# Two experts per gather and scatter, and overflow numbers fetched ahead, in the mixture-of-experts stage of a two-layer encoder step

## The edit

- An expert pair shares one gather of 128 full rows (64 of each expert), one scatter, one down step and one table product with all 128 columns; the row buffers hold two pairs where they held four experts. Both parts of the down weights of a pair are reloaded when the pair's down step has ended.
- The stores to `hbuf` are issued by SyncE, each as soon as its rows are evacuated, where ScalarE issued them all. A one-element exponential is put ahead of the evacuation.
- The overflow jobs' weights are loaded as gate and up of both experts, then down of both, where each expert's 3 MB came in one piece.
- The first job's numbers are asked for after pair 1 and its rows are gathered after pair 4. The next job's numbers and rows are asked for ahead of the scatter of the job at hand, once the job's own rows have been transposed; the numbers that the scatter uses are copied first (`IDXS`).
- The second half of the columns of the result is read back by SyncE, the first by ScalarE, where ScalarE read both.

```diff
-        xselT = [take(512) for _ in range(2)]
         at_rows = at[0]
         htok = take(3 * D).rearrange("p (i d) -> p i d", i=3)
-        xsel = [cut(at_rows + n * 512, 512) for n in range(NROW)]
-        ysel = [take(512) for _ in range(NROW)]
+        xsel = [cut(at_rows + n * D, D) for n in range(2)]
+        xselT = [cut(at_rows + 2 * D, D), take(D)]
+        ysel = [take(D) for _ in range(2)]
         hsil, hid, hidT = ([take(P) for _ in range(2)] for _ in range(3))
...
+        def hrows(layer):
+            return hbuf[layer].rearrange("(t h) d -> t (h d)", h=2)
+        def rows_back(eng, layer, h):
+            zr = zbuf[layer].rearrange("(r t h) d -> t r h d", r=2, h=2)
+            for i, n in enumerate(TOK):
+                eng.dma_start(zin[0:n, i, :, h * 512:(h + 1) * 512], zr[i * P:i * P + n, :, h, :])\
+                    .then_inc(s[f"z_in{h}"], 16)
...
                     gate_up_dma(e, layer)
                     down_dma(e, layer)
-                for e in range(NSLOT, NE):
-                    sp.wait_ge(s["gu_mm"], layer * NE + e - NSLOT + 1)
-                    gate_up_dma(e, layer)
-                    sp.wait_ge(s["dn_mm"], layer * NE + e - NSLOT + 1)
-                    down_dma(e, layer)
+                for i, n in enumerate(TOK):
+                    sp.wait_ge(s["ht_evac"], 6 * layer + 2 * i + 2)
+                    sp.dma_start(hrows(layer)[i * P:i * P + n, :], htok[0:n, i, :]).then_inc(s["hbuf_out"], 16)
+                for e in range(NE - NSLOT):
+                    sp.wait_ge(s["gu_mm"], layer * NE + e + 1)
+                    gate_up_dma(e + NSLOT, layer)
+                    if e % 2:
+                        sp.wait_ge(s["dn_mm"], layer * NPAIR + e // 2 + 1)
+                        for e2 in (e - 1, e):
+                            down_dma(e2 + NSLOT, layer)
+                sp.wait_ge(s["dn_mm"], layer * NPAIR + (NE - NSLOT) // 2 + 1)
+                down_dma(NE - 1, layer)
                 sp.wait_ge(s["jobs_ready"], layer + 1)
                 np_, before = further(sp, layer)
                 with sp.If(np_ > 0):
                     with sp.Fori(0, np_) as j:
                         sp.wait_ge(s["o_dn"], (before + j) * 2 + AHEAD)
+                        ej = []
                         for b in range(2):
-                            sp.wait_ge(s["dn_mm"], layer * NE + JSLOT[b] + NSLOT * (USES[JSLOT[b]] - 1) + 1)
-                            ej = sp.value_load(JI[layer][0:1, bass.ds(j * 2 + b, 1)], min_val=0, max_val=NE - 1)
-                            expert_dma(JSLOT[b], ej, layer, s[f"o_in{b}"])
+                            last = JSLOT[b] + NSLOT * (USES[JSLOT[b]] - 1)
+                            sp.wait_ge(s["gu_mm"], layer * NE + last + 1)
+                            ej.append(sp.value_load(JI[layer][0:1, bass.ds(j * 2 + b, 1)], min_val=0, max_val=NE - 1))
+                            expert_dma(JSLOT[b], ej[b], layer, slice(0, WCOL), s[f"o_in{b}"])
+                        for b in range(2):
+                            last = JSLOT[b] + NSLOT * (USES[JSLOT[b]] - 1)
+                            sp.wait_ge(s["dn_mm"], layer * NPAIR + last // 2 + 1)
+                            expert_dma(JSLOT[b], ej[b], layer, slice(WCOL, ECOL), s[f"o_in{b + 2}"])
+                    sp.wait_ge(s["o_free"], np_ + before + AHEAD)
+                    constant(sp)
+                for i in range(2):
+                    sp.wait_ge(s[f"z_scat{i}"], 16 * (layer + 1) * NPAIR // 2)
+                rows_back(sp, layer, 1)
...
-                        e = 4 * g + e4
+                    if g == 3:
+                        pe.wait_ge(s["ent_ready"], layer + 1)
+                    for q in range(2):
+                        pair = 2 * g + q
                         for i, n in enumerate(TOK):
-                            for r in HALF:
-                                last = mm(ps[r, 6 + g % 2, 4 * e:4 * e + 3], sel[0:n, i, e4, :],
-                                          val[0:n, i, e, :], start=i == 0, stop=i == 2)
+                            at = (i * 4 + 2 * q) * C
+                            v6 = (i * NE + 2 * pair) * 3
+                            last = mm(ps[:, 6 + g % 2, 8 * pair:8 * pair + 6], SEL[g % 2][0:n, at:at + 2 * C],
+                                      VAL[0:n, v6:v6 + 6], start=i == 0, stop=i == 2)
...
-                    pe.wait_ge(s[f"gath{e % NROW}"], 16 * (layer * NE // NROW + e // NROW + 1))
-                    rows_in(xsel[e % NROW], e % 2).then_inc(s["xt_mm"], 1)
+                n0, p0 = layer * NE, layer * NPAIR
+                def step_t(p):
+                    pe.wait_ge(s[f"gath{p % 2}"], 16 * ((p0 + p) // 2 + 1))
+                    for k in range(KT):
+                        last = tr(ps[:, k // 4, k % 4 * P:(k % 4 + 1) * P], xsel[p % 2][:, k * P:(k + 1) * P], P)
+                        if k % 4 == 3:
+                            last.then_inc(s["xt_mm"], 1)
                 def step_u(e):
                     pe.wait_ge(s[f"e_in{e % NSLOT}"], 16 * (layer * USES[e % NSLOT] + e // NSLOT + 1))
-                    pe.wait_ge(s["xt_act"], n0 + e + 1)
-                    gate_up(e % NSLOT, e % 2).then_inc(s["gu_mm"], 1)
+                    pe.wait_ge(s["xt_act"], 2 * (p0 + e // 2 + 1))
+                    if e >= 2:
...
-                def step_d(e):
-                    pe.wait_ge(s["ht2_ready"], n0 + e + 1)
-                    pe.wait_ge(s[f"e_dn{e % NSLOT}"], 16 * (layer * USES[e % NSLOT] + e // NSLOT + 1))
-                    if n0 + e >= 2:
-                        pe.wait_ge(s["y_dve"], n0 + e - 1 + AHEAD)
-                    down(e % NSLOT, e % 2).then_inc(s["dn_mm"], 1)
+                def step_d(p):
+                    pe.wait_ge(s["ht2_ready"], n0 + 2 * p + 2)
+                    for e in (2 * p, 2 * p + 1):
+                        pe.wait_ge(s[f"e_dn{e % NSLOT}"], 16 * (layer * USES[e % NSLOT] + e // NSLOT + 1))
+                    pe.wait_ge(s["y_dve"], 2 * (p0 + p) + AHEAD)
+                    for n in range(2):
+                        for f in range(2):
+                            for b in range(2):
+                                last = mm(ps[HALF[b], 4 + n, :], hidT[b][:, f * C:(f + 1) * C],
+                                          ewd[(2 * p + b) % NSLOT][:, f, n * 512:(n + 1) * 512],
+                                          start=f == 0, stop=f == 1)
+                    last.then_inc(s["dn_mm"], 1)
                 step_t(0)
                 for e in range(NE):
-                    if e + 1 < NE:
-                        step_t(e + 1)
                     step_u(e)
                     if e < 2:
                         tables(2 + e)
                     if e:
-                        step_d(e - 1)
-                    step_h(e)
-                step_d(NE - 1)
+                        step_h(e - 1)
+                    if e % 2 == 0:
+                        if e + 2 < NE:
+                            step_t(e // 2 + 1)
+                        if e:
+                            step_d(e // 2 - 1)
+                step_h(NE - 1)
+                step_d(NPAIR - 1)
...
+                            pe.wait_ge(s[f"o_in{b + 2}"], n * 16 + 16)
...
                 def table(g):
                     dve.wait_ge(s["sel_mm"], 4 * layer + g + 1)
-                    t4, p4 = (x.rearrange("p (e c) -> p e c", c=4)[:, 4 * g:4 * g + 4, :]
-                              for x in (TBL[:], ps[:, 6 + g % 2, 0:64]))
-                    did(V.tensor_scalar(t4[:, :, 0:2], p4[:, :, 0:2], norow, None, ALU.add))
-                    did(V.tensor_copy(t4[:, :, 2].bitcast(F32), p4[:, :, 2]))
+                    t4 = TBL[:].rearrange("p (q c) -> p q c", c=4)[:, 2 * g:2 * g + 2, :]
+                    p6 = ps[:, 6 + g % 2, 0:64].rearrange("p (q c) -> p q c", c=8)[:, 2 * g:2 * g + 2, :]
+                    for b, r in enumerate((slice(0, 64), slice(64, 128))):
+                        did(V.tensor_scalar(t4[r, :, 0:2], p6[r, :, 3 * b:3 * b + 2], norow[r, :], None, ALU.add))
+                    for b, r in enumerate((slice(0, 64), slice(64, 128))):
...
-                    if n0 + e >= NROW:
-                        dve.wait_ge(s[f"z_scat{e % NROW}"], 16 * ((n0 + e) // NROW))
-                    weighted(e % 2, ysel[e % NROW], TBL[:, 4 * e + 2:4 * e + 3]).then_inc(s["y_dve"], 1)
+                def step_d(p):
+                    dve.wait_ge(s["dn_mm"], layer * NPAIR + p + 1)
+                    if layer * NPAIR + p >= 2:
+                        dve.wait_ge(s[f"z_scat{p % 2}"], 16 * ((layer * NPAIR + p) // 2))
+                    for n in range(2):
+                        weighted(n, ysel[p % 2][:, n * 512:(n + 1) * 512], TBL[:, 4 * p + 2:4 * p + 3])\
+                            .then_inc(s["y_dve"], 1)
                 for e in range(NE):
+                    if e == 1:
+                        table(3)
+                    if e:
+                        step_h(e - 1)
                     step_u(e)
```

(140 more changed lines are left out.)

25 lines of the change are left out of this document (11 added, 14 removed).

## The computation

```python
D_MODEL, DEPTH, N_GROUPS, EXP_PER_GROUP, EXP_HIDDEN, TOP_K_INNER = 1024, 2, 4, 4, 256, 2

def _hmoe(h, rg_w, rg_b, re_w, re_b, wg, wu, wd):
    ...
    gsel = jnp.argmax(gl, -1)                       # one group of four experts per token
    ...
    top_v, top_i = lax.top_k(el_sel, TOP_K_INNER)   # two experts inside it
    top_w = jax.nn.softmax(top_v, -1) * gprob
    eid = gsel[:, None] * EXP_PER_GROUP + top_i
    comb = jnp.sum(jax.nn.one_hot(eid, N_EXPERTS, dtype=F32) * top_w[..., None], 1)
    hid = jax.nn.silu(jnp.einsum('nd,edf->nef', xf, wg)) * jnp.einsum('nd,edf->nef', xf, wu)
    hid = hid * comb[:, :, None].astype(hid.dtype)
    return jnp.einsum('nef,efd->nd', hid, wd).reshape(bsz, t, d)

    # in _trunk, for each layer l
    h = x * (1 + sc2) + sh2
    y = _hmoe(h, ...)
    x = _layer_norm(ALPHA * x + gt2 * y, p['ln_g'][l, 1], p['ln_b'][l, 1])
```

## The kernel as it stood

| | before |
|---|---|
| median of 3 runs | 1068.65 us |
| the profiled execution, its own time | 1069.3 us |
| its span | 1067.6 us |
| TensorE matmul (PE) busy | 873.5 us, 82% |
| VectorE (DVE) busy | 329.4 us, 31% |
| ScalarE (ACT) busy | 232.4 us, 22% |
| GpSimd (POOL) busy | 183.9 us, 17% |
| moved by DMA | 230.46 MB, mean 216 GB/s |
| chain that ended last, by engine | PE 63%, DMA 21%, DVE 5%, issue 4%, ACT 3%, POOL 1% |
| chain, `DMA arena<-in_experts` | 5% |
| chain, `DMA IDXJ<-tbl` | 3% |
| chain, `DMA arena<-hbuf,TBL` | 2% |

### One profiled run, no edit

The page is one execution under the profiler, slowest core; times in us unless marked ns, Lnnn a source line. Parts: engine busy times, 40 slices in busy tenths (PEclk is TensorE's granted clock), DMA queues, the critical chain, the costliest instruction groups (busy, mean ns, idle before and its releaser), DMA issues.

```text
span 1067.6 us, 19274 instructions
## 1 busy us (share of the span) xinstructions
PE 873.5 (82%) x8306; PEld 587.5 (55%) x8306; DVE 329.4 (31%) x833; ACT 232.4 (22%) x519; POOL 183.9 (17%) x228
## 2 busy tenths in 40 slices
PE   2799999899984787989871799888889959999634
PEld 0377667789873564645440467545457737555312
DVE  0523342445425444311113401221221353211134
ACT  0312225223210313111100313222222131111003
POOL 0100003011100024542102210000000235431132
PEclk9799989999998896899986899999889978989966
DMA  9732222240337551699955944546545734999631
GB/s 384 309 149 88 79 79 87 85 160 5 124 145 293 208 217 75 224 416 421 427 215 184 403 160 145 216 165 263 211 194 199 317 124 160 419 417 425 292 106 44
DMA packets 28996, 230.46 MB, mean 216 GB/s; under 512 B 7216, under 2 KB 7632, under 8 KB 14288
## 3 DMA queue, kind: packets, MB, share of 16 engines
q1 hardware_dynamic: 16704, 203.95, 47.5%
q0 software_dynamic: 8576, 15.83, 4.1%
q10 hardware_dynamic: 3632, 9.47, 2.6%
HBM read 223.21 MB, written 16.32 MB: 224 GB/s over the span
## 4 chain that ended last, share of the span: by engine, by line
PE 63%; DMA 21%; DVE 5%; issue 4%; ACT 3%; POOL 1%; POOLq 1%; SPq 0%; ACTq 0%; DVEq 0%
PE ps L605 20%; PE ps L939 9%; DMA arena<-in_w 7%; PE ps L731 5%; DMA arena<-in_experts 5%; PE ps L626 4%; PE ps L950 3%; PE ps L592 3%; PE ps L738 3%; DMA IDXJ<-tbl 3%; PE ps L918 2%; DMA arena<-hbuf,TBL 2%; PE ps L1071 2%; DMA ring<-in_w 2%; DMA arena<-in_cv 1%
## 5 line engine op out<-in xcount | busy, mean ns | idle before, releaser
L605 PE MATMUL ps<-arena,ring 128*128 128x288 f32 x896 | 231.2, 420 | 16.0 <-ACT arena L1892 6.0
L605 PEld LDWEIGHTS ps<-arena,ring 128*128 128x128 f32 x896 | 172.6, 195 | 75.4 <-issue 20.7
L939 PE MATMUL ps<-arena 128*64 128x256 f32 x960 | 122.9, 414 | 14.4 <-DMA arena<-in_experts 14.4
L939 PEld LDWEIGHTS ps<-arena 128*64 128x64 f32 x960 | 72.3, 149 | 57.8 <-issue 24.6
L592 PE MATMUL ps<-con,arena 128*128 128x128 f32 (+3 forms) x398 | 69.1, 303 | 36.1 <-DVEq L1657 26.1
L592 PEld LDWEIGHTS ps<-con,arena 128*128 128x128 f32 (+3 forms) x398 | 48.0, 149 | 84.6 <-issue 38.3
L626 PE MATMUL ps<-arena,csil 128*32 128x512 f32 x256 | 39.1, 740 | 37.5 <-DMA arena<-in_w 37.5
L731 PE MATMUL ps<-arena 64*64 64x64 f32 x1888 | 63.2, 219 | 4.3 <-issue 3.4
L731 PEld LDWEIGHTS ps<-arena 64*64 64x64 f32 x1888 | 60.0, 136 | 10.1 <-issue 8.3
L1602 DVE TENSOR_TENSOR arena<-arena,ps 128x128 f32<-128x128 f32 x36 | 10.4, 288 | 158.5 <-ACT arena L1922 158.2
L950 PE MATMUL ps<-arena 128*64 128x512 f32 x240 | 56.5, 594 | 1.6 <-DVE arena L1605 1.6
(11 more groups left out here) (294 smaller groups left out, 1139.5 us busy)
## 6 DMA issues: line engine op xcount, KB each, us to landing
arena<-in_experts SPq DMA_DIRECT2D x26, 2048.0 KB, 15.9
ring<-in_w SPq DMA_DIRECT2D x24, 2048.0 KB, 8.6
arena<-in_w SPq DMA_DIRECT2D x16, 2048.0 KB, 13.4
arena<-in_experts SPq DMA_DIRECT2D x26, 1024.0 KB, 15.6
ring<-in_experts SPq DMA_DIRECT2D x6, 2048.0 KB, 17.4
arena<-in_experts SPq DMA_DIRECT2D x4, 3072.0 KB, 25.7
ring<-in_experts SPq DMA_DIRECT2D x6, 1024.0 KB, 15.3
arena<-zbuf ACTq DMA_DIRECT2D x8, 512.0 KB, 5.8
```

The lines of the kernel that those rows point to most:

```text
L605: last = mm(ps[:, tile % 4, 0:T], wslot[j][:, k, o * P:(o + 1) * P], rhs_at(k), start=k == 0, stop=k == KT - 1)
L939: last = mm(ps[64 * j:64 * j + 64, 2 + b, 0:256], xselT[b][:, o:o + C], ewgu[slot][:, k, j * 256:(j + 1) * 256], start=k == 0, stop=k == K ...
```

## On the chip

New time over old: 1.1015, so slower.

The changed kernel takes 1177.98 us (median of 9 runs, 1172.74 to 1186.81) where the kernel before, beside it, took 1068.91 us: a ratio of 1.1015, 95% interval 1.0974 to 1.1056. The forecast was 1030 us. The profiled execution took 1175.19 us, with a span of 1173.3 us. All ratios here are worked out from fast executions, so they differ in the third digit from the quotients of the medians beside them.

The account below looks back on a forecast made before the run. The prediction took the DMA queues, not TensorE, to bound the expert loop. Loop gains of 15 us twice plus tails of 8 and 5 us made 43 us; less 4 us, 1068.65 - 39 gave about 1030 us, range 1016 to 1046 us.

Parts of the forecast that it names:

- the larger grain: Expert loop: two pair buffers, down weights reloaded by pairs, next job's numbers ahead of the scatter; 4 us taken off the gains.
- the premise: Middle of the expert loop: DMA queues always busy at about 420 GB/s, TensorE ahead, so late gathers and pairing matter little.
- The rival: Expert loop: gathers wait behind scatters, TensorE starves, 10 us per pair on several pairs, 1075 us; chance of slower 0.04.
- gains of 39 us: Whole kernel: 43 us of gains in loop and tail, less 4 us for grain, taken from 1068.65 us.
- The start: Before the first expert: earlier exponential, fewer table-product instructions, stores off ScalarE; first gate and up product 5 us earlier per layer.
- The pause: Between 419 and 450 us: second reload stands behind the first expert's down product; new order lets it go first, 4 us.
- the end: End of the weight stream: last load is a down weight, so no whole gate and up product follows; 6 us.
- The tail: After the experts: idle gather fetched ahead and split read-back, 8 us in the first layer, 5 us in the second.
- The split read-back: Tail of the first layer: result read back in halves by two engines, claimed to gain 2 us.

## Looking back

### Why the prediction was wrong: a wait that goes round two engines

**The main cause.** The changed kernel took 1178 us instead of 1069 us because its gathers became the pace of the expert loop. GpSimd issues the gather of pair p+3 behind the scatter of pair p. That scatter needs the down product of pair p. TensorE has put that product behind the transposes of pair p+2, which need the gather of p+2. So the gather of p+3 waits, round both engines, for the gather of p+2. Each turn pays one gather, in the first layer 8.5 to 17 us among the weight loads, then transposes (2.0 us), down product (4.3 to 5.7 us), weighting (1.4 us) and issue. A pair took 26 to 28 us, and TensorE waited 104.6 us for gathers, 12 times, where it had waited 7.2 us. With TensorE waiting so often, its granted clock in the loop was 0.77 to 0.78 where it had been 0.95 to 0.96. With nothing changed but the gather issued one scatter earlier, out of the same two buffers, TensorE waited 2.3 us for gathers, a pair took 12.6 us (its down product 3.6 us, at a granted clock of 1.00) and the kernel 1067.1 us, ratio to the kernel before 0.9941 (0.991 to 0.9972). With only TensorE's order turned round instead, down product ahead of the transposes, it took 1097.2 us and waited 29.3 us.

**The step that failed.** The prediction said that late gathers and the pairing change little in the middle of the loop, since the DMA queues are full and TensorE runs ahead on weights it already has. That was true of the kernel before, with a DMA share of 1.01 at about 420 GB/s from 450 to 525 us. It took the limit of the old order as a limit of the new one. In its sum the failed step is the term of 4 us taken off for the larger grain, where the closed ring cost about 110 us: 1178 us with it, 1067 us with it open. Seven gathers had been issued ahead of the first scatter, and each later one, of expert e+6, ahead of the scatter of expert e. Afterwards three pairs are ahead at first, and then each gather waits for the scatter of the pair three before it, whose down product TensorE computes only behind the transposes of the gather ahead. Once TensorE waits, it frees the weight slots late, the DMA share falls to 0.57 between 450 and 481 us, and the old limit is gone. With the gather issued early the share is 1.00 there again, and the premise holds. How far ahead a gather is issued can be read from the diff by writing both engines' orders side by side; the prediction did not do that.

**The rival was named and priced far too low.** The prediction's way to a slower kernel was that gathers wait behind scatters and TensorE starves, at 10 us per pair on several pairs: 1075 us, with 4% of the chances for slower. The mechanism is the one that came. The measured wait is 10.3 us per turn, so the size of one was right. But its 1075 us, 45 us above its own forecast, stand for four or five such pairs, and there were ten, five per layer: every pair whose gather stood behind a scatter. And the gains of 39 us that were to be set against them were not there. The reason given with it, two buffers, was wrong: two buffers are enough when the gather is issued early. Once the ring is closed, every turn pays.

**The pairing is cleared, the numbers only in part.** The old kernel, one expert per gather, with each gather moved behind a scatter in the same way, took 1366.9 us in one run, 266.9 us of it TensorE waiting for gathers. The ring alone does the damage, and pairs halve its turns. The overflow job's scatters put ahead of the next job's numbers left the changed kernel at 1183.1 us, the same within the noise. The first job's numbers and rows are another matter: inside the closed ring they stood ahead of a gather each once per layer, which went out 3.8 and 2.7 us later behind its scatter than the others in the first layer. So some 6 us of that layer's loss are theirs, an estimate from these two delays that no run tries.

**Why order and latency multiply.** With the weight reloads in the loop reduced to 16 numbers per partition, in one run, the closed ring cost 13.8 us of waiting and the kernel took 1068.6 us; its gathers landed 4.2 us after issue (median) where they take 9.9 us beside the full reloads.

**The start, forecast at 5 us per layer: nothing.** The first gate and up product starts at 429.93 us instead of 429.56 us in the first layer. From the first product that reads the normalised rows to the first table product it is 1.2 us less (16.4 instead of 17.6 us), but the way from there to the gate and up product grew from 10.15 to 11.16 us. The table product fell to a quarter of its instructions, 48 to 12, but only from 3.41 to 2.97 us, since the full-width instructions overlap less, and the doubled transposes wait for the first gather.

**The pause and the end, forecast at 4 and 6 us per layer: no gain that the profiles can show.** The DMA share between 419 and 450 us went only from 0.42 to 0.45, and to 0.49 with the gather issued early. With the gather issued early, so that the ring hides nothing, the stretch from the first table product to the last job's output is 139.9 us (414.28 to 554.19) where it was 143.3 us (419.41 to 562.70). But with the same loop and only one reader of the result it is 144.7 us (416.91 to 561.63), so 3 us are within what differs from one profile to the next. In the second layer it is 142.9 us where it was 143.7 us. With the gather early the last weights that held TensorE up landed 19.6 us earlier (5.1 us of that is an earlier first table product), but behind them now came an expert's product, a pair's down product and the whole overflow job. Nor was there much to win: with the reloads in the loop left out nearly altogether the kernel took 1068.6 us, 13.8 us of it waiting for gathers, so about 1055 us without those waits, an estimate from these two numbers: 12 us below the kernel with the gather early and all its reloads.

**The tail, forecast at 8 us in the first layer: 4 us up to the squares, 0.4 us behind the normalisation.** The idle gather did hold up the squares for about 6 us, and that went. From the last job's output to the squares it is 19.5 us with the gather issued early (554.19 to 573.64), where it was 23.4 us. But to the first product of the next stage it is 39.3 us (554.19 to 593.49), where it was 39.7 us (562.70 to 602.39). Part of the difference is the clock. TensorE's sums over the squares took 1.33 us for each of the first five pairs, while in the kernel before it was 0.75 us from the third pair on. By stretch (us; busy PE, PEld, DVE, ACT, POOL; PEclk, DMA share, GB/s), with the gather early, before, and with the gather early and one reader:

```profile
580.00:585.00 5.00, 5.00 (x13) 3.14 (x14) 1.93 (x6) 1.19 (x3) 1.60 (x2) 0.50 1.00 423
591.00:597.00 6.00, 5.39 (x24) 3.51 (x22) 2.77 (x10) 2.78 (x7) 2.97 (x4) 1.00 1.02 429
582.00:588.00 6.00, 6.00 (x27) 4.12 (x26) 2.57 (x8) 2.09 (x5) 3.17 (x4) 0.96 1.01 430
```

With one reader the same way is 33.1 us (561.63 to 594.69). In the second layer, forecast at 5 us, the way from the last job's output to the last sum over the squares is 29.8 us with the gather early, where it was 32.2 us. These are single profiles, and why the clock came back sooner or later was not tried.

The split read-back, counted as 2 us of gain, loses 2.2 us in the first layer and 1.5 us in the second: in the first, with ScalarE reading both halves alone, the first residual product came 12.13 us after the first read's issue, with two readers 14.31 us. With two readers VectorE starts on the first half 10.4 us after the issue and finds the second there when it is done; with one it starts 7.3 us after the issue and then waits 1.1 us for the second. The Trainium skill says why in DMA: Bandwidth & Descriptors, section Issuing engines are not separate DMA queues: transfers issued by several engines run on the same 16 DMA engines and interleave, and only issue time is saved. The trace agrees: issuing the six reads took 1.49 us instead of 2.95 us in the kernel before, and the first half landed later.

So even with the ring open the forecast of 39 us was far too large: 0.6% was gained, about 6 us. With one reader instead of two it was 1.0% (ratio 0.986 to 0.9938).

### What to carry to other kernels

When a change makes loads coarser or reduces how far ahead they are issued, write down for each engine, in the order of its program, what stands behind what, and look for a loop that contains a load: its latency is then paid once per turn, whatever was saturated before. Measure that latency in the loaded stretch, not in a quiet one: the first gather here took 3.49 us and the later ones up to 16.74 us. The number of buffers is not the number of loads in flight; the place of the issue decides it, and moving it costs no memory.

### What the runs showed of the hardware that was not expected

**Fewer table products, hardly less time.** A line of the changed kernel's timeline (start us, us, engine, what):

```profile
418.77 2.97 PE L947 MATMUL ps<-VAL,arena 128*128 128x6 f32 x12 [1.47 <-DVE arena L1579]
```

12 products with 128 stationary columns take 2.97 us, 248 ns each from start to start, where 48 with 64 columns, whose outputs alternate between the two halves of the partitions, took 3.41 us, 71 ns each. One weight load was 333 ns (median) against 227 ns. The Trainium skill, TensorE: Matmul & The Clock Gate, section LDWEIGHTS (loading the stationary operand), says that a weight load goes by its columns, and in Part 3: Packing small matmuls, that products placed on different tiles of the array run concurrently; the trace agrees with both in direction, but the load did not double with the columns.

**A gain of 9 us was gone two stages later.** With the gather issued one scatter earlier, the last normalisation of the first layer ended 9 us ahead of the kernel before (593.49 against 602.39 us for the next product; 3.9 us of that were there ahead of the expert stage, 397.89 against 401.81 us), but the second layer's output projection began 1.7 us behind it (820.51 against 818.84 us). The attention stage between shows a lower granted clock. Kernel with the gather early, by stretch (us; busy PE, PEld, DVE, ACT, POOL; PEclk, DMA share, GB/s):

```profile
670.00:690.00 20.00, 19.50 (x111) 9.55 (x110) 5.66 (x20) 6.05 (x20) 0.00 (x0) 0.66 0.53 211
690.00:710.00 20.00, 16.77 (x103) 9.48 (x101) 2.57 (x7) 3.39 (x9) 0.00 (x0) 0.80 0.56 211
```

The kernel before, in the same stretches:

```profile
670.00:690.00 20.00, 19.32 (x123) 12.71 (x121) 3.34 (x12) 5.04 (x14) 0.00 (x0) 1.00 0.50 201
690.00:710.00 20.00, 13.66 (x91) 6.51 (x91) 3.39 (x13) 4.30 (x15) 0.00 (x0) 0.91 0.46 165
```

TensorE was at 2.4 GHz nearly throughout in the one, and between that and 1.2 GHz in the other, where four small attention products of the chain took 1.15 us instead of 0.64 us. From 650 to 670 us both had been busy for 20 of 20 us at 1.00. The same kernel with one reader of the result showed it too (0.71 from 690 to 710 us), the changed kernel did not (0.91 in the stretch that answers to it). Why the clock falls in these kernels and not in the others was not tried and stays open. It is one profile of each.
